# A hybrid sparse-attention layer on eight cores: score tiles issued three ahead in masked phases, and a reordered modulation prefix

## The edit

In phases 9 to 16 scores are issued three tiles ahead of PV in place of two. TensorE also takes the second rows of modulation slabs 26, 28, 30 and 31 (and the first matmul of each quarter's PSUM bank is the one that starts it). On the queue of loads, weight slab 2 is put ahead of x tile 7. On ScalarE the sums of squares of x tiles 4 and 5 stand between the first and the second half of group 0's modulation; those of tiles 6 and 7 move up by one step each.

```diff
--- before.py
+++ after.py
@@ -151,7 +151,7 @@
 
 def attention(p):
 
-    ahead = 1 if p < 9 else 2
+    ahead = 1 if p < 9 else 3
     yield 3.0, None
     for k in range(ahead):
         yield 0.25, ("S", k)
@@ -449,7 +449,7 @@
                   + [("Q", 6, 3), ("Q", 6, 0), ("Q", 7, 3), ("Q", 6, 1), ("Q", 6, 2), ("Q", 7, 0), ("Q", 7, 1), ("Q", 7, 2)])
         qi_order = [step[1:] for step in prefix if step[0] == "Q"]
         quarters = (0, 2, 1, 3)
-        shared = range(0, 22, 2)
+        shared = (*range(0, 22, 2), 26, 28, 30, 31)
 
         def slab(n):
 
@@ -526,9 +526,10 @@
                     load_x((n - 12) // 2)
             load(0)
             load_early(1)
-            for tb in (4, 5, 6, 7):
+            for tb in (4, 5, 6):
                 load_x(tb)
             load(2)
+            load_x(7)
             e.wait_ge(*a_x.at(0, 14))
             e.wait_ge(*v_x.at(0, 15))
             load_early(3)
@@ -731,7 +732,7 @@
                 e.activation(out=xT0[:, :, dh * 128:(dh + 1) * 128], in_=PS[dh % 4].rearrange("p (t n) -> p t n", t=4),
                              func=AF.Identity).then_inc(*a_x.up("T", dh))
 
-            squares = {("T", 0): (4, 5), ("K", 0): (6,), ("Q", 0, 0): (7,), ("Q", 0, 1): (10,), ("Q", 1, 1): (11,), ("Q", 2, 0): (8,), ("Q", 2, 1): (9,),
+            squares = {("T", 0): (6,), ("K", 0): (7,), ("Q", 0, 1): (10,), ("Q", 1, 1): (11,), ("Q", 2, 0): (8,), ("Q", 2, 1): (9,),
                        ("T", 2): (12,), ("K", 2): (13,), ("Q", 0, 2): (14,), ("Q", 1, 2): (15,)}
             for step in prefix:
                 G = step[-1]
@@ -741,8 +742,12 @@
                             n = 24 + dh // 2
                             if dh == 0:
                                 e.wait_ge(*v_mod.at("A", 0))
-                            e.wait_ge(*v_ada.at(n, 1))
+                            e.wait_ge(*v_ada.at(n, 0 if n in shared else 1))
+                            if n in shared:
+                                e.wait_ge(*t_ada.at(n))
                         elif G == 0 and dh == 8:
+                            sum_sq(4)
+                            sum_sq(5)
                             e.wait_ge(*v_mod.at("A", 1))
                         e.wait_ge(*(t_x.at(G, dh) if G else a_x.at("T", dh)))
                         src = PS[dh % 4] if G else xT0[:, :, dh * 128:(dh + 1) * 128]
@@ -951,7 +956,9 @@
                     modulation_half(0)
                     e.wait_ge(*v_mod.at("A", 0))
                 if n >= 28:
-                    e.wait_ge(*v_ada.at(n - 4, 1))
+                    e.wait_ge(*v_ada.at(n - 4, 0 if n - 4 in shared else 1))
+                    if n - 4 in shared:
+                        e.wait_ge(*t_ada.at(n - 4))
                     modulate(0, 2 * (n - 28) + 1)
             modulation_half(1)
             e.wait_ge(*v_mod.at("A", 1))
@@ -1172,15 +1179,15 @@
                 e.wait_ge(*d_ada[n % 8].at(n))
                 for j in range(8 * q, 8 * q + 8):
                     ins = e.matmul(out=PS[4 + n // 8][:, j % 8:j % 8 + 1], lhsT=adaw[n % 8][:, 1, (j % 8) * 128:(j % 8 + 1) * 128],
-                                   rhs=sc[:, 2 * r + 1:2 * r + 2], start=(j % 8 == 0 and r == 0), stop=False)
+                                   rhs=sc[:, 2 * r + 1:2 * r + 2], start=(j % 8 == 0 and n in (0, 8, 16, 26)), stop=False)
                 ins.then_inc(*t_ada.up(n))
 
             def column_sums(n):
                 q = quarters[n // 8]
-                e.wait_ge(*v_ada.at(n, 1))
+                e.wait_ge(*v_ada.at(n, 0 if n in shared else 1))
                 for j in range(8 * q, 8 * q + 8):
                     ins = e.matmul(out=PS[4 + n // 8][:, j % 8:j % 8 + 1], lhsT=adas[:, j * 128:(j + 1) * 128], rhs=onesf[:, 0:1],
-                                   start=(n == 31 and j % 8 == 0), stop=(j % 8 == 7))
+                                   start=False, stop=(j % 8 == 7))
                 ins.then_inc(*t_mod.up("T", q))
 
             def transposes(G, columns=range(16)):
```

## The computation

```python
D_MODEL = 2048; SEQ = 2048; BATCH = 8          # one batch item per core

def _hybrid_layer(x, c, w_ada, b_ada, g_norm, w_in, ...):
    mod = jax.nn.silu(c) @ w_ada + b_ada
    shift, scale, gate = jnp.split(mod, 3, axis=-1)
    h = _rms_norm(x, g_norm) * (1.0 + scale[:, None, :]) + shift[:, None, :]
    proj = h @ w_in                                  # 2048 -> 9296 columns
    qa, ka, va, za, q_idx, k_idx, w_idx, qb, kb, vb, zb = jnp.split(proj, COL_SPLITS, axis=-1)
    ...                                              # per-head RMS norms of q and k
    ya = _dsa_attention(...)   # 8 heads: top-256 keys by an index score, causal, ALiBi, softmax
    yb = _moba_attention(...)  # 8 heads: own block of 256 and the best 3 past blocks, ALiBi, softmax
    y = jnp.concatenate([ya * silu(za), yb * silu(zb)], axis=-1) @ w_out
    return x + gate[:, None, :] * y
```

## The kernel as it stood

| | us |
|---|---|
| time, median of 3 (lowest, highest) | 2086.23 (2085.82, 2086.38) |
| the profiled execution's own time | 2087.82 |
| its span, slowest core (all cores) | 2086.3 (2077.7 to 2086.3) |
| TensorE busy | 1939.5 (93%) |
| VectorE busy / ScalarE busy | 1176.1 / 1233.9 |

### Profiler output for the unedited kernel

The page is one execution under the profiler, slowest core; times in us unless marked ns, Lnnn a source line. Parts: engine busy times, 40 slices in busy tenths (PEclk is TensorE's granted clock), DMA queues, the critical chain, the costliest instruction groups (busy, mean ns, idle before and its releaser), DMA issues.

```text
span 2086.3 us, 52533 instructions; the slowest of 8 cores (2077.7 to 2086.3 us)
## 1 busy us (share of the span) xinstructions
PE 1939.5 (93%) x17823; PEld 1285.6 (62%) x17823; DVE 1176.1 (56%) x2304; ACT 1233.9 (59%) x2690; POOL 202.7 (10%) x213
## 2 busy tenths in 40 slices
PE   4449999999999999999999999999999999989999
PEld 4436546566675747576666766756757767644444
DVE  3464402564647486675757494756765655655343
ACT  0247436788978777877778666786665665631000
POOL 0011210101000000101000001011011011320000
PEclk9979999999999999999999999999999999999999
DMA  9987441202122021302111112443342122774555
GB/s 281 327 258 236 110 118 42 69 27 50 52 52 52 26 56 27 77 27 69 35 49 47 47 49 82 116 112 95 97 130 67 46 78 73 191 225 135 154 153 142
DMA packets 253329, 213.06 MB, mean 102 GB/s; under 512 B 25361, under 2 KB 218257, under 8 KB 251025
## 3 DMA queue, kind: packets, MB, share of 16 engines
q1 hardware_dynamic: 239250, 189.25, 32.8%
q10 hardware_dynamic: 13824, 20.45, 2.8%
HBM read 185.03 MB, written 24.64 MB: 100 GB/s over the span
## 4 chain that ended last, share of the span: by engine, by line
PE 76%; DVE 7%; ACT 5%; issue 5%; DMA 4%; SPq 3%; POOL 0%; ACTq 0%; DVEq 0%; POOLq 0%
PE ps L1293 19%; PE ps L1297 16%; PE ps L1274 10%; PE ps L1344 5%; PE ps L1313 5%; PE ps L1354 5%; PE ps L1366 5%; PE ps L1213 4%; DMA hT<-w_ada 2%; ACT P L805 2%; PE ps L1321 2%; DMA stg<-w_in 2%; SPq L520 2%; PE ps L1303 1%; PE ps L1199 1%
## 5 line engine op out<-in xcount | busy, mean ns | idle before, releaser
L805 ACT ACTIVATE P<-ps,small 128x128 bf16<-128x128 f32 (+2 forms) x1088 | 465.7, 484 | 209.1 <-PE ps L1313 125.5
L1293 PE MATMUL ps<-W,hT 128*128 128x128 bf16 x8192 | 531.6, 219 | 4.7 <-DVE RP L1050 4.7
L1297 PE MATMUL ps<-hT,W 128*128 128x512 bf16 x2048 | 510.9, 379 | 3.4 <-DVE RP L1035 3.0
L1293 PEld LDWEIGHTS ps<-W,hT 128*128 128x128 bf16 x8192 | 482.3, 98 | 29.6 <-issue 10.4
L849 ACT ACTIVATE M<-ps 128x512 bf16<-128x512 f32 (+3 forms) x608 | 326.9, 552 | 105.2 <-PE ps L1354 93.7
L1297 PEld LDWEIGHTS ps<-hT,W 128*128 128x128 bf16 x2048 | 191.2, 98 | 195.5 <-issue 7.3
L1082 DVE TENSOR_TENSOR P<-P,mask 128x512 bf16<-128x512 bf16 (+1 forms) x320 | 210.6, 666 | 169.3 <-ACT P L805 167.6
L1121 DVE TENSOR_SCALAR_CACHE_REDUCE M<-RI,small 128x384 uint8<-128x384 f32 (+7 forms) x196 | 285.0, 1475 | 4.2 <-PE ps L1354 1.0
L652 POOL CAST W<-stg 128x1024 bf16<-128x1024 f32 x138 | 146.3, 1085 | 1321.7 <-PE ps L1293 696.5
L1344 PE MATMUL ps<-RP,P 128*128 128x129 bf16 x2176 | 229.2, 220 | 27.0 <-DVE yt L1095 13.5
L1344 PEld LDWEIGHTS ps<-RP,P 128*128 128x128 bf16 x2176 | 165.0, 98 | 115.6 <-issue 39.9
(11 more groups left out here) (136 smaller groups left out, 1951.6 us busy)
## 6 DMA issues: line engine op xcount, KB each, us to landing
stg<-w_in SPq DMA_DIRECT2D x138, 512.0 KB, 4.8
hT<-w_ada SPq DMA_DIRECT2D x32, 1024.0 KB, 22.9
M<-w_ada SPq DMA_DIRECT2D x64, 256.0 KB, 2.9
bmT<-x SPq DMA_DIRECT2D x42, 256.0 KB, 4.7
out<-sd ACTq DMA_DIRECT2D x42, 256.0 KB, 4.8
RI<-x SPq DMA_DIRECT2D x8, 1024.0 KB, 18.6
stg<-w_out SPq DMA_DIRECT2D x16, 512.0 KB, 6.1
M<-w_out SPq DMA_DIRECT2D x16, 512.0 KB, 6.9
```

The source lines that it names most:

```text
L805: ins = e.activation(out=Pt[k % 4][:, lo:hi], in_=PS[n % 3][:, lo:hi], func=AF.Exp, bias=biasc[:, bcol:bcol + 1], scale=1.0)
L1293: ins = e.matmul(out=bank[:, qh * 128:(qh + 1) * 128], lhsT=hT[:, dh, tb * 128:(tb + 1) * 128], rhs=W[r][:, dh, :], start=(dh == 0), stop= ...
L1297: ins = e.matmul(out=bank, lhsT=W[r][:, dh, :], rhs=hT[:, dh, i * 512:(i + 1) * 512], start=(dh == 0), stop=(dh == 15))
```

## Forecast, written ahead of the run

TensorE was taken to bound the masked phases, a chain through ScalarE and VectorE the prefix's end. 2086.2 - 10 (masked phases) + 5.5 (prefix), with some waits coming back elsewhere, gave 2083 us, range 2075 to 2091.

## On the chip

The kernel now needs 0.54% less time.

The changed kernel takes 0.9946 of the time before, 95% interval 0.9934 to 0.9958: 11.3 us less than 2086.2 us, near 2075 us. Its own executions took 2075.91 to 2076.15 us; the profiled one is among them, with 2076.06 us.

A forecast was written before the change was run, and what follows sets the result against it.

The forecast's parts named there:

- both terms: Masked phases: gain of about 10 us from the third score tile; prefix: loss of about 5.5 us.
- The gain of three ahead: Masked phases: about 10 us, 8 from TensorE's waits for masked tiles and 2 from those for the gated output.
- The way in which it could have come out slower: Mask waits come from VectorE's backlog, third tile gains almost nothing, prefix loses 6 us: about 2092 us; chance of slower 0.16.
- the ring of three banks: Masked phases: the score ring is as far ahead as before, so it adds no wait of its own.
- the chain forecast: Prefix: sums delay group 0's modulation to about 150 us; group 1's transposes begin near 166 us, not 162.45.
- this term of the sum: Prefix: a loss of about 5.5 us in the kernel's time.
- little of it would be absorbed: Behind the prefix: little of the 5.5 us loss is absorbed, because TensorE is full there.
- One step of that chain: Prefix: four rows at 1.3 us leave VectorE, so modulation vectors are ready near 138.5 us, not 144.
- Some waits come back elsewhere: Whole kernel: some of the removed waits return in other places; no separate size given, included in the 2083 us.

## Looking back

### Why the prediction was right in its range and the direction of both terms, and wrong on the sizes and some steps

The prediction was 2083 us, between 2075 and 2091, with no change beyond 0.2% likeliest; the time came out near 2075 us (its executions took 2075.9 to 2076.2 us), 0.54% faster and at the fast edge. The main cause is the third score tile ahead: with that line alone the kernel took 0.9930 of the time before (0.9910 to 0.9949), about 14.6 us less, and 11.3 us of it are left with the new prefix. The prefix gave some 3 us back: 3.3 us by this difference of two ratios, whose intervals overlap, and 2 us with the prefix changed alone (1.0010, 0.9998 to 1.0022).

- **The gain of three ahead was put at 10 us and measured 14.6: the mis-sized term.** The forecast took two thirds of the 12.3 us that TensorE's PV matmuls wait for masked tiles, and 2 of the 13.5 us that they wait for VectorE to take the finished output out of the banks (the gated output). The waits fell by 11.4 us (to 0.9) and by 4.6 us (to 8.9). It priced the third tile by its own 0.35 us score matmul. But with it a whole further step of the static order, all the matmuls between one PV and the next, stands between a tile's score and its PV: a phase of 40 tiles lasts 74 to 82 us in phases 9 to 14, so a step is about 2 us (an estimate from these numbers), and of the 18 mask waits only two, of 3.0 and 2.4 us, were longer. Why the second wait fell by more than forecast, no run separates; with the mask left out and two ahead it fell too, from 9.5 to 3.5 us in phases 9 to 15 (with three ahead to 6.0; means of eight cores).
- **It left out what follows a wait.** After 3.0 us without work TensorE ran eight 512-column matmuls in 3.00 us and four in 1.65, which take 1.89 and 1.03 us at full clock: 1.7 us more. The kernel with three ahead in phase 16 alone gained 4.9 us in the output stage, and its TensorE idle time there fell by 2.9 us only. By the record of the granted clock, matmuls at the lower level account for about 1.2 us of the rest (mean of eight cores); 0.8 us stays unplaced. The Trainium skill, "TensorE: Matmul & The Clock Gate", section "Wait — 56ns, not 53.3ns?", gives 426.7 ns from start to start for 512 columns on a cold array and 215.7 ns on a warm one. The trace agrees: at the start of the output stage of the changed kernel eight such matmuls began 3.37 us before the next one (421 ns each) right after a wait, at a granted clock of 0.50 (1.2 GHz), and 1.72 us (215 ns each) later, at 1.00.
- **The way in which it could have come out slower was a backlog of VectorE that the third tile would not pass.** It is the reverse: the backlog is real, and the third tile passes it. With the mask multiplications left out and two tiles ahead the kernel took 0.9894 (0.9865 to 0.9923), and TensorE's idle time in phases 10 to 12 was 3.8 us, as with three ahead (3.7) and not as before (8.7). In the output stage a mask of 0.28 us stood behind an output tile that waited 4.24 us for its store. The Trainium skill, "PSUM — Partial Sum Buffer", section "Engine vs sequencer instructions", says that VectorE's queue is strictly first in, first out. The trace agrees: the exponential of this mask's tile had ended at 1865.57 us, and the mask began at 1868.35 us, as the last operation of the output tile ahead of it ended. Three ahead doesn't take VectorE's work away, it puts other matmuls in front of the one that needs the mask.
- **That the ring of three banks adds no wait of its own missed, by little.** The changed kernel has a new wait of 1.5 us in which a score matmul waits for the exponential that frees its bank.
- **The prefix loses by the chain forecast, in its traces.** Two sums of squares ahead of the second half of the modulation, late index keys, two scalings, transposes on a TensorE at the low level (granted clock 0.50 in their first 3.3 us): forecast to begin near 166 us, they did at 165.7 on the slowest core. Counted from the landing of weight slab 0, phase 0 starts 5.4 us later (171.4 against 166.0), where 5.5 was forecast; in clock time of the profiles only 3.7 us (301.4 against 297.7), since the data happened to land earlier. With ScalarE's sums of squares alone put back in the old order 3.0 of the 5.4 us went. In the time the loss was 2 to 3.3 us, so this term of the sum was too large. That little of it would be absorbed held in one pair of profiles (with three ahead, 4.7 us at phase 0 and 4.8 at the last matmul) and not in the other (with two ahead, 2.6 us and 1.0).
- **One step of that chain was right by luck, and did not matter.** The vectors were to be ready at 138.5 us, 5.5 us earlier, since four rows at 1.3 us leave VectorE; they were, at 138.7 on the mean. But counted from the landing of weight slab 0 they come 8.3 and 8.9 us behind it with the new prefix and 8.7 with the old (8.8 with the old order of the sums, 7.3 with the old order of the loads too). VectorE does finish some 4 us earlier; TensorE's matmuls for the last slabs end about when VectorE's rows used to. On one core, with the old order of the sums, they were 32 matmuls in 6.83 us at a granted clock of 0.50, and the sums over the partitions began 5.5 us after VectorE's last row had ended. The work left one engine and became the tail of another. In the changed kernel nothing gains from earlier vectors either: on all eight cores ScalarE still waited for x tile 4 and did its two sums, and took up the second half of the modulation 1.7 to 10.8 us after the vectors were ready.
- **"Some waits come back elsewhere" held**, but small: 2.3 us for the reload of y at the first output tile, and 1.0 us more for the squares of the head norms, beside the 1.5 us above.

What the late mask consists of is both its own time and its place in VectorE's order: in phases 9 to 12 of the kernel before, over the waits for it, it started 0.39 us after the exponential had ended, mostly behind a gate row or a copy of a value projection, and took 0.84 us, and the mean wait was 0.35 us. These are 4.0 of the 13.0 us of mask waits (means of eight cores); most of the others fall in phase 15 and the output stage. What stays open is how the loss of the prefix shows in the time: alone it measured 1.0010, with an interval that holds 1. The traces place it, and they are one profile for each kernel.

### What to carry to other kernels

- When a consumer waits many short times for a producer two steps back in a static order, one more step of lookahead can remove almost all of it, if buffers are there (here 11.4 of 12.3 us): compare each wait with a whole step of that order and not with the one matmul that moves, and add the matmuls at the lower clock that follow the long ones.
- Before a wait on data that is still in flight is put into an in-order engine's queue, ask what that engine would finish meanwhile; here two sums for tiles that were still landing held back four activations whose inputs were ready (on the slowest core from 137.9 to 148.55 us).
- Moving work to a second engine shortens a chain only if the second one is done earlier than the first was, and if nothing else holds what follows. Compare profiles from a landing, not from the start of the span, where the landings scatter.

### What the runs showed of the hardware

- Landings scatter by as much as the effects in the prefix: weight slab 0 landed between 129.6 and 132.8 us (means of eight cores) in eight profiles of kernels that had issued the same loads up to there, and on single cores of the kernel before the modulation vectors came at 137.8 to 144.5 us.
- A 128x1 float32 matmul took 115 ns back to back at a granted clock of 1.00 (16 in 1.84 us, from 129.75 us) and 222 ns at 0.50 (16 in 3.55 us, from 133.80 us), so the clock level nearly doubles the price of work moved to TensorE. Earlier the same matmuls also took 222 ns (16 in 3.55 us from 119.20 us) while the view of that stretch shows a clock of 1.00. That 1.00 is no measurement: the clock record of this core (the slowest of the changed kernel) begins at 126.5 us, on the others at 100.4 to 154.9 us, and a stretch without a record is counted as full clock. In a prefix the time of like matmuls tells the level.
